# Two-block transformer on one core: GEMM quarters in every attention step, and compressed scores and turns in the units' banks

**Profiler page.** The page is one execution under the profiler, slowest core; times in us unless marked ns, Lnnn a source line. Parts: engine busy times, 40 slices in busy tenths (PEclk is TensorE's granted clock), DMA queues, the critical chain, the costliest instruction groups (busy, mean ns, idle before and its releaser), DMA issues.

```text
span 1890.5 us, 28094 instructions
## 1 busy us (share of the span) xinstructions
PE 1835.7 (97%) x10354; PEld 1463.3 (77%) x10354; DVE 1121.3 (59%) x1627; ACT 659.7 (35%) x1146; POOL 1530.4 (81%) x1093
## 2 busy tenths in 40 slices
PE   8998899999999999988999999999999999999997
PEld 6776678888888877766888888888877777778885
DVE  4778865574366456888546415767846667650342
ACT  4356652110011232767321001123556665640112
POOL 8993569988888898715998878988799998689994
PEclk9999999999999999999999999999999999999999
DMA  5251023443344223300234333532223333323231
GB/s 200 79 162 40 13 68 110 135 132 101 100 134 123 89 79 104 120 13 24 89 102 145 121 95 106 153 116 77 89 84 87 97 85 93 83 77 101 89 100 45
DMA packets 68690, 182.53 MB, mean 97 GB/s; under 512 B 23888, under 2 KB 24144, under 8 KB 68432
## 3 DMA queue, kind: packets, MB, share of 16 engines
q1 hardware_dynamic: 60480, 154.48, 26.3%
q10 hardware_dynamic: 8080, 26.32, 4.4%
HBM read 178.67 MB, written 2.10 MB: 96 GB/s over the span
## 4 chain that ended last, share of the span: by engine, by line
PE 78%; DVE 8%; POOL 6%; issue 4%; ACT 3%; DMA 0%; SPq 0%; POOLq 0%; DVEq 0%; ACTq 0%
PE PS L454 23%; PE PS L458 23%; PE PS L457 23%; POOL w_lo L2325 3%; DVE work L1887 2%; POOL w_hi L2320 2%; POOL w_hi L2318 1%; PE PS L997 1%; DVE PS L1842 1%; ACT work L1282 1%; PE PS L690 1%; PE PS L586 1%; PE PS L918 1%; PE PS L955 1%; ACT work L1304 1%
## 5 line engine op out<-in xcount | busy, mean ns | idle before, releaser
L2325 POOL TENSOR_TENSOR w_lo<-raw,w_hi 128x256 fp32r<-128x256 f32 (+2 forms) x606 | 786.3, 1297 | 64.9 <-ACT w_hi L1389 16.8
L454 PE MATMUL PS<-a_hi,w_hi 128*128 128x512 f32 x1168 | 462.8, 396 | 5.6 <-POOL w_lo L2325 5.0
L458 PE MATMUL PS<-a_hi,w_lo 128*128 128x512 f32 x1168 | 455.5, 390 | 0.0
L457 PE MATMUL PS<-a_lo,w_hi 128*128 128x512 f32 x1168 | 455.5, 390 | 0.0
L2318 POOL TENSOR_SCALAR w_hi<-raw 128x512 fp32r<-128x512 f32 x226 | 372.4, 1648 | 100.8 <-PE PS L454 84.7
L2320 POOL TENSOR_TENSOR w_hi<-raw,const 128x1024 fp32r<-128x1024 f32 (+1 forms) x192 | 339.6, 1769 | 100.9 <-PE PS L454 95.2
L454 PEld LDWEIGHTS PS<-a_hi,w_hi 128*128 128x128 f32 x1168 | 219.5, 188 | 62.2 <-issue 8.4
L458 PEld LDWEIGHTS PS<-a_hi,w_lo 128*128 128x128 f32 x1168 | 219.7, 188 | 46.7
L457 PEld LDWEIGHTS PS<-a_lo,w_hi 128*128 128x128 f32 x1168 | 219.8, 188 | 44.7 <-issue 0.7
L454 PE MATMUL PS<-b_hi,w_hi 128*128 128x512 f32 x552 | 222.1, 402 | 3.4 <-ACT zs L1462 2.9
L457 PE MATMUL PS<-b_lo,w_hi 128*128 128x512 f32 x552 | 215.2, 390 | 0.0
(11 more groups left out here) (343 smaller groups left out, 2687.4 us busy)
## 6 DMA issues: line engine op xcount, KB each, us to landing
raw<-weights SPq DMA_DIRECT2D x278, 512.0 KB, 3.5
work<-mod_w ACTq DMA_DIRECT2D x24, 512.0 KB, 3.5
work<-cmp_w ACTq DMA_DIRECT2D x4, 1024.0 KB, 7.2
proj<-cmp_w ACTq DMA_DIRECT2D x4, 1024.0 KB, 5.6
bias<-rpb SPq DMA_DIRECT2D x256, 12.0 KB
rgw<-rgw ACTq DMA_DIRECT2D x8, 256.0 KB, 2.7
out<-xc SPq DMA_DIRECT2D x8, 256.0 KB, 2.6
const<-const SPq DMA_DIRECT2D x1, 1436.5 KB, 15.1
```

The lines of the kernel that those rows point to most:

```text
L454: ins = nc.tensor.matmul(out, wh, hi, start=start, stop=False)
L457: nc.tensor.matmul(out, wh, lo, start=False, stop=False)
L458: return nc.tensor.matmul(out, wl, hi, start=False, stop=stop)
L2325: ins = G.tensor_tensor(w_lo[:, r, k, :], raw[:, r, k, :], w_hi[:, r, k, :].bitcast(F32), ALU.subtract)
```

**Starting point.**

| | before |
|---|---|
| median of 3 runs | 1898.04 us |
| profiled execution, its own time | 1893.17 us |
| span in the profile | 1890.5 us |
| TensorE busy | 1835.7 us, 97% |
| VectorE busy | 1121.3 us, 59% |
| ScalarE busy | 659.7 us, 35% |
| GpSimd busy | 1530.4 us, 81% |
| mean granted TensorE clock | 0.992 |

**Reference program.**

```python
S, D, P, HD = 512, 1024, 128, 64      # 8 heads in 2 groups
for l in range(2):
    h = rmsnorm(x, attn_norm[l])
    q, kc, vc, ksl, vsl, kwn, vwn, gts, gq, gk, gv, ga, gr, uv = split_columns(h @ w_in[l])
    # attention of one head, three branches with sigmoid gates:
    o = (g0 * softmax(q @ kcmp.T + mask) @ vcmp      # 31 compressed blocks
       + g1 * softmax(q @ ksl.T + causal) @ vsl      # all 512 keys
       + g2 * softmax(q @ kwn.T + causal) @ vwn)     # window of 512
    x = x + concat([o_nsa, o_gla, o_sg]) @ w_out[l]
    x = x + (silu(h2 @ w_gate[l]) * (h2 @ w_up[l])) @ w_down[l]
```

**Patch.** Each of the three projection GEMMs is cut into four quarters, of two 128x128 products each, and spread over steps 0 to 11, one quarter a step. The gating products move from steps 13 and 14 to 12 and 13. Of the output products in the last step, the first two move to step 14. The compressed scores of a pair are made with the scores of unit 0, 4, 12 or 20, in the last 128 columns of banks 0 and 1, as matmuls of 64 rows and 32 columns; the compressed turns are made with the turns of a pair's first unit, in free columns of banks 4 and 5, as 64x64 blocks. ScalarE's copy of the compressed turns moves ahead of its copy of that unit, and VectorE's masking of the compressed scores from the end of its step to the start.

```diff
-HALVES = {v + h: (name, h) for v, name in ((2, "su1"), (6, "gr0"), (10, "gr1")) for h in range(2)}
+QUARTERS = {v + q: (name, q) for v, name in ((0, "su1"), (4, "gr0"), (8, "gr1")) for q in range(4)}
+COMPRESSED_WITH = (0, 4, 12, 20)
-GATING_AT = (13, 14)
+GATING_AT = (12, 13)
...
# TensorE, scores(u), for each head hh, ahead of the unit's own matmul:
+                        if u in COMPRESSED_WITH:
+                            pair = COMPRESSED_WITH.index(u)
+                            for n in range(NT):
+                                nc.tensor.matmul(PS[:, 2 * br + hh, S - P + 32 * n:S - P + 32 * n + 32],
+                                                 proj[p0:p0 + HD, pair, n * P:(n + 1) * P],
+                                                 kblk[p0:p0 + HD, pair // (HEADS // GROUPS // 2), 32 * hh:32 * hh + 32],
+                                                 start=True, stop=True)
...
# TensorE, turn(u), behind the unit's own turns:
+                    if u % (2 * NT) == 0:
+                        pe.wait_ge(scaledc.sem, scaledc.seen_by("pe"))
+                        for n in range(NT):
+                            for r in range(2):
+                                q = slice(HD * r, HD * r + HD)
+                                ins = nc.tensor.transpose(PS[0:64, 4 + r, P + n * HD:P + (n + 1) * HD],
+                                                          Pc[q, n, :, :].rearrange("p h c -> p (h c)"), ident[q, q])
...
-                def half_gemm(name, h):
+                def quarter(name, q):
-                    if h == 0 and claim((l, name), 7):
+                    if q == 0 and claim((l, name), 7):
                         pe.wait_ge(*room((l, name)))
-                    for k in range(h * KT // 2, (h + 1) * KT // 2):
+                    for k in (2 * q, 2 * q + 1):
                         ins = product(PS[:, 7, :], a_hi[:, k, :], a_lo[:, k, :], k == 0, k == KT - 1)
...
# TensorE, the end of a step:
                     values(2 * v)
-                    if step == 0:
-                        turn_compressed(j)
-                    if step == 1 and j + 1 < HEADS // 2:
-                        compressed_scores(j + 1)
-                    elif v in HALVES:
-                        half_gemm(*HALVES[v])
+                    if v in QUARTERS:
+                        quarter(*QUARTERS[v])
                     elif v in GATING_AT:
                         spatial_gating(GATING_AT.index(v))
-                    elif v == U // 2 - 1:
-                        pe.wait_ge(h_lo.sem, h_lo.seen_by("pe", OUT_READY))
-                        out_products(0, early)
+                    elif v == U // 2 - 2:
+                        pe.wait_ge(h_lo.sem, h_lo.seen_by("pe", OUT_READY - 1))
+                        out_products(0, early[:-1])
+                    else:
+                        pe.wait_ge(h_lo.sem, h_lo.seen_by("pe"))
+                        out_products(0, early[-1:])
                         out_products(1, early)
...
# ScalarE, turned_copy(u), ahead of the unit's own copy:
+                    if u % (2 * NT) == 0:
+                        A(PTc[:, u // (2 * NT) % 2, :].rearrange("p (r n) -> p r n", r=2), PS[0:64, 4:6, P:P + S // 2], ACT.Copy)\
+                            .then_inc(ptc_ok.sem, 1)
...
# VectorE, a step:
                     j, step = v // NT, v % NT
+                    if step == 1 and j + 1 < HEADS // 2:
+                        compressed_masked(j + 1)
                     for u in (2 * v + 2, 2 * v + 3):
                         if u < U:
                             maxima(u)
...
-                    if step == 1 and j + 1 < HEADS // 2:
-                        compressed_masked(j + 1)
```

More of the change, by code:

```diff
@@ L134, in stream_plan @@
         out += [("in", l, name) for name, bank in BEFORE]
-        out += [("in", l, name) for v, (name, h) in sorted(HALVES.items()) if h == 0]
+        out += [("in", l, name) for v, (name, q) in sorted(QUARTERS.items()) if q == 0]
         out += [("out", l, m) for m in range(KT)]
@@ L373, in build @@
         gating_ok = Signal("gating_ok")
+        ptc_ok = Signal("ptc_ok")
         su_ok = Signal("su_ok")
@@ L752, in compressed_product @@
                 def compressed_product(j):
-                    pe.wait_ge(*emptying((l, "PTc", j)))
-                    nc.tensor.matmul(PS[:, 6, :], vblk[:, j // (HEADS // GROUPS // 2), :], PTc[:, j % 2, :],
-                                     start=False, stop=False)
-                def half_gemm(name, h):
-                    if h == 0 and claim((l, name), 7):
+                    pe.wait_ge(ptc_ok.sem, ptc_ok.seen_by("pe"))
+                    nc.tensor.matmul(PS[:, 6, :], vblk[:, j // (HEADS // GROUPS // 2), :],
+                                     PTc[:, j % 2, :].rearrange("p (r n c) -> p n r c", r=2, c=HD), start=False, stop=False)
+                def quarter(name, q):
+                    if q == 0 and claim((l, name), 7):
                         pe.wait_ge(*room((l, name)))
-                    for k in range(h * KT // 2, (h + 1) * KT // 2):
+                    for k in (2 * q, 2 * q + 1):
                         ins = product(PS[:, 7, :], a_hi[:, k, :], a_lo[:, k, :], k == 0, k == KT - 1)
-                    if h == 1:
+                    if q == 3:
                         ins.then_inc(filling((l, name))[0], 1)
@@ L813, in _ @@
                 pe.wait_ge(*emptying((l, "vwn", "T")))
-                compressed_scores(0)
                 scores(0)
@@ L1291, in compressed_exps @@
                     act.wait_ge(expc_ok.sem, expc_ok.raised())
[L1293 to L1296, removed]
                 def turned_copy(u):
@@ L1303, in turned_copy @@
                     act.wait_ge(*filling((l, "PT", u)))
+                    if u % (2 * NT) == 0:
+                        A(PTc[:, u // (2 * NT) % 2, :].rearrange("p (r n) -> p r n", r=2), PS[0:64, 4:6, P:P + S // 2], ACT.Copy)\
+                            .then_inc(ptc_ok.sem, 1)
+                        act.wait_ge(ptc_ok.sem, ptc_ok.raised())
                     A(work[:, 4 + 2 * (u % 2):6 + 2 * (u % 2), 0:w], PS[:, 4:6, 0:w], ACT.Copy)\
@@ L1331, in _ @@
                             act.wait_ge(done.sem, done.raised())
-                    if step == 0:
-                        compressed_turned(j)
-                    elif step == 2 and j + 1 < HEADS // 2:
+                    if step == 2 and j + 1 < HEADS // 2:
                         compressed_exps(j + 1)
@@ L1846, in compressed_masked @@
                 def compressed_masked(j):
-                    dve.wait_ge(*filling((l, "Sc", j)))
-                    sc = PS[:, 7, 0:NT * 64].rearrange("p (n h c) -> p n h c", h=2, c=32)[:, :, :, 0:NC]
+                    u = COMPRESSED_WITH[j]
+                    for hh in range(2):
+                        dve.wait_ge(*filling((l, "S", hh, u)))
+                    sc = PS[:, 0:2, S - P:S].rearrange("p h (n c) -> p n h c", c=32)[:, :, :, 0:NC]
                     pc = Pc[:, :, :, 0:NC]
                     if j:
-                        dve.wait_ge(*filling((l, "PTc", j - 1)))
-                    TT(pc, sc, cm.unsqueeze(2).to_broadcast([P, NT, 2, NC]), ALU.add).then_inc(emptied((l, "Sc", j)), 1)
-                    dve.wait_ge(*emptying((l, "Sc", j)))
+                        dve.wait_ge(*filling((l, "PT", (j - 1) * 2 * NT)))
+                    TT(pc, sc, cm.unsqueeze(2).to_broadcast([P, NT, 2, NC]), ALU.add).then_inc(dve_chain.sem, 1)
+                    dve.wait_ge(dve_chain.sem, dve_chain.raised())
                 def compressed_distances(j):
@@ L1919, in out_low, with evict_last @@
                     dve.wait_ge(h_lo.sem, h_lo.raised())
-                def evict_half(name):
+                def evict_last(name):
                     dve.wait_ge(*filling((l, name)))
@@ L1949, in _ @@
                             maxima(u)
-                    if v - 1 in HALVES and HALVES[v - 1][1] == 1:
-                        evict_half(HALVES[v - 1][0])
+                    if v - 1 in QUARTERS and QUARTERS[v - 1][1] == 3:
+                        evict_last(QUARTERS[v - 1][0])
                     if v - 1 in GATING_AT:
```

**Effect.** New time over old: 1.006, so slower.

| | before | after |
|---|---|---|
| median | 1897.15 us (1894.48 to 1898.21, 5 runs) | 1908.08 us (1904.32 to 1910.66, 5 runs) |
| profiled execution, its own time | 1893.17 us | 1904.97 us |
| span in the profile | 1890.5 us | 1903.2 us |
| mean granted TensorE clock, profiled | 0.992 | 0.991 |

The ratio is 1.006, 95% interval 1.0049 to 1.0071. The five runs of the changed kernel spread with their clock: 1904.32 us at a mean granted clock of 0.992, 1904.97 at 0.991, 1908.08 at 0.989, 1910.53 and 1910.66 at 0.985.

What follows compares the result with a forecast made beforehand. VectorE was taken to bound the kernel more than TensorE where the change acts. The terms 2.4 + 1.5 - 3.6 - 1.3 gave -1.0 us a layer, -2 us over both: 1896 us, range 1885 to 1905.

Steps and rivals of the forecast that it cites:

- Narrow scores: Compressed scores as twice as many narrow matmuls before the units' scores: 0.5 us more each, about 1.5 us a layer.
- VectorE bounds the kernel more than TensorE does: Where the change acts, 175 to 185 us: VectorE busy 9.24 us, TensorE 7.40, so TensorE waits inside the attention stage.
- The slower rival: Steps 1, 5, 9: VectorE needing both heads' compressed scores is the chain, some 1.5 us more each, 1905 us; slower 0.24.
- The wait for the eviction is only moved: First layer, bank 7: first quarters in steps 4 and 8 and gating product in 12 wait instead of compressed turns.
- GEMM quarters behind that wait: After bank 7's eviction: 1.4 us of GEMM instead of 0.60 us of turns, about 0.8 us more three times, 2.4 a layer.
- shorter steps elsewhere: Steps 2, 3, 6, 7, 10 and 11 lose 1.4 us of TensorE work each; counted 0.6 us each, 3.6 us a layer gained.
- the output products moved at the end: 1.4 us of output products move from the last step into the one that waits: 1.3 us a layer gained.

**Why the prediction was wrong.**

The forecast was 1896 us, within 1885 to 1905; the kernel takes 1908.08 us, 11 us more than before.

**The main cause.** In steps 1, 5 and 9 of each layer's 16 attention steps, TensorE now makes the scores of the compressed branch ahead of the units' own scores, as twice as many matmuls of half the rows and columns. (The eight heads are taken as four pairs; a unit is a block of 128 queries in one of the two full branches, and a step takes two.) VectorE waits for all of them before it masks and takes its maxima, so they stand in a serial line that bounds these steps. With the narrow matmuls of pairs 1 to 3 left out and all else of the change kept, the kernel took 1895.93 us, against 1896.09 before the change. Put alone into the kernel before, with VectorE's masking moved to the start of its step, they cost it 18 us (1913.65 us).

**How they cost it.** In two ways.
- The line is longer. At full clock, from VectorE's eviction of bank 7 of the accumulator memory to its mask of the compressed scores, it is 5.28 us with them and 3.74 us without: 1.54 us for 16 instructions (each of the 8 matmuls is two), 0.096 us each. That stands twice a layer, in steps 5 and 9. Step 1 is 6.62 us without them and 7.08 us with them. An estimate from these: 2 x 1.54 + 0.46 = 3.5 us a layer, 7 us in all. With TensorE's waits filled by matmuls of zeros in both kernels, which put both at a mean clock of 0.996, the changed kernel took 1903.7 us and the kernel before 1897.87 us, 5.8 us less.
- TensorE's clock. In one profiled execution it was at 0.50 (1.2 GHz) from 216 to 220 us and at 0.58 from there to 228 us, after TensorE had been busy for only 2.87 of the 6 us before. Step 9 of the first layer, which lies there, took 10.91 us; the same step of the second layer, at a clock of 1.00, took 6.82 us, 4.1 us less. That filler took the changed kernel from 1908.08 to 1903.7 us, 4.4 us less by the medians, and 3.3 us less if each is set against the kernel before run beside it; of this the run-to-run spread can be a part.

The two come to some 11 us. That is a rough estimate: the profiled executions with and without the narrow matmuls, 1904.97 and 1897.71 us, lie only 7.3 us apart, and the mean clock differs from run to run (0.992 to 0.985 in five runs of the changed kernel).

**Each step of the prediction.**
- *Narrow scores at 0.5 us more each, 1.5 us a layer*: this is the term that failed. They lengthened the line by 1.54 us each in steps 5 and 9 at full clock, and with them went 12.2 us over both layers, where 3 us had been counted. It was priced by the increase over the old matmuls (1.10 us), but those stood at the end of TensorE's step and not on the chain: in step 5 of the second layer the chain of the kernel before holds no TensorE work. What counts is all that is newly on the line.
- *VectorE bounds the kernel more than TensorE does where the change acts, and is starved little*: the rest of the same error. It was read from the window of 175 to 185 us, with VectorE busy for 9.24 us and TensorE for 7.40. In the next window, 185 to 195 us, where step 5 lies, TensorE was busy for 9.91 us and VectorE for 7.53, at a clock of 0.83. VectorE waited 1.0 us for the units' scores before the change and 9.8 us for the compressed ones after it, in the first layer.
- *The slower rival* (VectorE needing both heads' compressed scores before its first maximum in steps 1, 5 and 9, some 1.5 us each, for 1905 us) had the mechanism and, in steps 5 and 9, the size; step 1 grew by 0.46 us only, and the clock was not in it.
- *The wait for the eviction is only moved*: right. It was 7.6 us, and it is 5.5 us ahead of the quarters and 1.9 us ahead of the gating product.
- *GEMM quarters behind that wait cost 2.4 us a layer, shorter steps elsewhere give 3.6 and the output products moved at the end 1.3*: together a gain of 2.5 us a layer, 5 us in all, and this missed too, since the change without its narrow matmuls only takes the time of the kernel before (ratio 1.0001, 0.9989 to 1.0013). In the second layer, at full clock and without the narrow matmuls, steps 4 and 5 took 0.98 us more (0.8 forecast) and steps 6 and 7 gave 0.77 us (1.2 forecast). The quarters of steps 0 and 1 had been given no price: from the first turns of the first layer to those of step 2 it was 10.10 us before (154.92 to 165.02) and 11.18 us without the narrow matmuls (155.33 to 166.51), 1.08 us more for steps 0 and 1, against 1.14 us that steps 2 and 3 gave (16.09 and 14.95 us up to the unit's turns of step 4). The end of the stage was not separated.
- *Nothing of the clock* was in the sum, though it was worked out beside a window at 0.83.

**What the order costs.** With VectorE's eviction ahead of its maxima the changed kernel took 1899.52 us, 8.6 us less by the medians, though the narrow matmuls were still in it; the loss against the kernel before beside it was 4.0 us, not 10.9. So the narrow matmuls cost the 11 us where TensorE comes to them late, behind that eviction; with TensorE early, most of it goes.

**What fell on the way.** That work behind the eviction was the main cause: with each projection GEMM back in two halves in its old steps, and the compressed scores and turns left in the units' banks, the kernel took 1912.98 us, 4.9 us more still; with each GEMM over three steps instead it took 1916.0 us. That the clock alone explained the loss: with the scores alone in the units' banks, matmuls of zeros ahead of the waits brought the clock from 0.982 to 0.994 and the time from 1913.65 to 1908.14 us only. With the same filler and the old scores it is 1897.87 us, so 10.3 us are left for the longer line in the old schedule. That the turns in the units' banks cost: with turns and scores there it was 1912.98 us, with the scores alone 1913.65 us.

**What stays open.** Why the quarters beat the halves by 4.9 us once the scores are shared: the piece of GEMM ahead of the narrow matmuls, which keeps TensorE at work, fits the clocks, but it was not run apart from the other moves. And how the 11 us divide between line and clock is known by estimate only.

**What to carry to other kernels.**

Price work by where it will stand, not by how much it grows: 1.1 us of old compressed scores at the end of TensorE's step were off the chain, and the 1.54 us that the new ones add between a wait and what the next engine waits for cost all of themselves, and more once the clock fell. Before moving work to the head of such a line, look at what already stands there after the last wait; here one change of order on the other engine cut the loss from 10.9 to 4.0 us. Price the same way the place that work moves to: the quarters put into steps 0 and 1 took back what steps 2 and 3 gave. And when one part of a combined change is suspected, leave that part out of the changed kernel and add it alone to the old one: here both named the same part (1895.93 us without it, 1913.65 us with it alone), while undoing the other parts made things worse (1912.98 us).

**What the runs showed of the hardware.**

Halving the rows of a matmul did not halve its cost. The weight load of 64 rows by 128 columns for the narrow scores took 188 ns, and that of 128 by 128 for the old ones 192 ns (medians). Rows and output columns were halved together, and the sixteen new instructions lengthened the line by 0.096 us each; the eight old ones came 0.118 us apart, an estimate from their 1.10 us less the 0.275 us of the last, over seven. Twice as many at four fifths of the spacing is what made 1.54 us. The page "TensorE: Matmul & The Clock Gate" of the Trainium skill, section "LDWEIGHTS (loading the stationary operand)", says that a load's time goes by its columns, not its rows; the two durations here agree.

The clock did not fall each time that TensorE waited. In one execution of the changed kernel the waits of 2.45 and 3.07 us in the first layer were followed by stretches at 0.83 and 0.50, and those of 2.46 and 3.08 us in the second by 1.00 throughout. The kernel before had stretches at half clock too (a mean of 0.992) and gained nothing in the sum by filler that took it to 0.996 (1897.87 us), while the same filler took the kernel with shared scores alone from 1913.65 to 1908.14 us. This fits a half clock that costs most where TensorE's work is on the line, but the filler's own length, 4.1 us in place of waits of 2.5 us, blurs both numbers. The same program also spread from run to run with its clock: 1904.32 us at 0.992, 1910.66 us at 0.985.
